# Moving a rotation, the query's partners and a weight split in the local stage, and one gate's modulation into the feed-forward stage

## What was changed

In the local stage the fourth key's rotation moves from piece 30 to piece 26 of VectorE's order, and the query's rotation from piece 40 (`PIECES // 2 + KD` with 64 pieces) to 36. ScalarE sends the query's partners after job 12 instead of job 8. ScalarE splits a weight one job earlier where the next job is a key job. The eight columns of the modulation for G_FFN leave the local stage (48 pieces and 6 groups instead of 64 and 8): their 16 pieces are loaded, weighed and summed in the feed-forward stage, one for every second up-projection job, with eight 128x1 matmuls ahead of the last up-projection job.

```diff
--- before.py
+++ after.py
@@ -1267,7 +1267,7 @@
     NQ = REACH
     BANKS = 6
     WM = 5
-    MOD1, MOD2 = G_MIX, MOD_CHUNKS
+    MOD1, MOD2 = G_MIX, G_FFN
     GROUPS = (MOD2 - MOD1) * P // BANK
     PER = BANK // P
     with ExitStack() as ctx:
@@ -1333,7 +1333,7 @@
                 last_job[c - 1] = j
 
         PIECES = KD * GROUPS
-        FIRST_SUM, ROTATE_AT = 2 * KH, (0, 4, 16, 30)
+        FIRST_SUM, ROTATE_AT, Q_ROTATE_AT, PARTNERS_AT = 2 * KH, (0, 4, 16, 26), 36, 2 * KH + 4
         sums_at = {FIRST_SUM + (len(jobs) - FIRST_SUM) * (g + 1) // GROUPS - 1: g for g in range(GROUPS)}
         block_ctx = ExitStack()
         block = block_ctx.enter_context(nc.Block())
@@ -1507,15 +1507,16 @@
                     if c >= 2:
                         act.wait_ge(rotated, c - 1)
                     partners(partner[:, c % 2, :], k[:, c, :], part_in[c % 2])
-                if j == 2 * KH:
-                    act.wait_ge(evac, j)
+                if j == PARTNERS_AT:
+                    act.wait_ge(evac, 2 * KH)
                     act.wait_ge(rotated, KH)
                     partners(q_partner, q, qp_in)
                 for c in range(ring.slots, len(order)):
                     if last_job[c - ring.slots] == j:
                         ring.load(act, c, d["w_in"][order[c]], j + 1)
 
-                while split < len(order) and last_job[split - ring.slots] < j:
+                long_next = j + 1 < len(jobs) and jobs[j + 1][0] == "k"
+                while split < len(order) and last_job[split - ring.slots] < j + long_next:
                     ring.split_hi(act, split)
                     split += 1
 
@@ -1597,7 +1598,7 @@
             for n in range(PIECES):
                 if n in ROTATE_AT:
                     rotate(ROTATE_AT.index(n))
-                if n == PIECES // 2 + KD:
+                if n == Q_ROTATE_AT:
                     dve.wait_ge(qp_in, 64)
                     tt(q_rot[:, :, :], q[:, :, :], mine(cos), ALU.mult).then_inc(rot_step, 1)
                     tt(q_partner[:, :, :], q_partner[:, :, :], mine(sin), ALU.mult).then_inc(rot_step, 1)
@@ -2143,6 +2144,8 @@
     BANKS = 8
     N = 2 * FF_CHUNKS
     BY_VECTOR = KD - 2
+    WM, GATE_GROUPS, GATE_AT, GATE_COL = 4, KD * P // BANK, 1, 384
+    PIECES, PER = KD * GATE_GROUPS, BANK // P
     with ExitStack() as ctx:
         sb, ps, sem, sems = scope(nc, ctx, "up")
         ring = core.ring
@@ -2152,6 +2155,7 @@
         out, sq = sb("out", [P, KD, OWN]), sb("sq", [P, KD, OWN])
         out_rs, eps = sb("out_rs", [P, OWN]), sb("eps", [P, 1])
         gain, table_ahead = sb("gain", [P, KD]), sb("table_ahead", [P, 1])
+        wm, gate_sum, ones = sb("wm", [P, WM, BANK]), sb("gate_sum", [P, GATE_GROUPS, BANK]), sb("ones", [P, 1])
         acc = ps("acc", [P, BANKS, BANK])
         corec, branch, x1, norm_col, rs = core.corec, core.branch, core.x1, core.col, core.rs_mix
 
@@ -2163,8 +2167,10 @@
             sem(n) for n in ("out_mm", "evac", "squared", "ms_done", "eps_set", "rooted", "rs_done", "gained", "scaled", "final"))
         pool_scaled, pool_final = sem("pool_scaled"), sem("pool_final")
         mix_inverse, x1_whole = sem("mix_inverse"), sem("x1_whole")
+        wm_in = [sem(f"wm_in{m}") for m in range(WM)]
+        ones_set, gate_step, gate_mm, gate_sums = (sem(n) for n in ("ones_set", "gate_step", "gate_mm", "gate_sums"))
         out_order = [(N + n) % BANKS for n in range(KD)]
-        MS_BANK = out_order[0]
+        MS_BANK, GATE_BANK = out_order[0], (N - 1) % BANKS
         block_ctx = ExitStack()
         block = block_ctx.enter_context(nc.Block())
         col = lambda name, c: vec[:, VEC[name] + c:VEC[name] + c + 1]
@@ -2183,8 +2189,17 @@
 
         @block.sync
         def _(sp):
+            def load_gate(n):
+
+                g, kk = divmod(n, KD)
+                if n >= WM:
+                    sp.wait_ge(gate_step, n - WM + 1)
+                sp.dma_start(wm[:, n % WM, :], d["w_mod"][:, kk // (KD // 2), kk % (KD // 2), ds(P * G_FFN + BANK * g, BANK)]).then_inc(wm_in[n % WM], 16)
+
             for c in range(S, N):
                 ring.load(sp, base + c, d["w_up"][c])
+                if c % 2 == 0 and 0 <= c // 2 - S // 2 - 1 < PIECES:
+                    load_gate(c // 2 - S // 2 - 1)
 
             for k in range(S):
                 ring.load(sp, base + N + k, d["w_down"][k].rearrange("p (n c) -> p n c", c=P))
@@ -2200,9 +2215,10 @@
 
         @block.gpsimd
         def _(pool):
+            pool.memset(eps[:, :], RMS_EPS).then_inc(eps_set, 1)
+            pool.memset(ones[:, :], 1.0).then_inc(ones_set, 1)
             for c in range(base + S - 2, base + N + S - 2):
                 ring.split_lo(pool, c)
-            pool.memset(eps[:, :], RMS_EPS).then_inc(eps_set, 1)
             for k in range(S - 2, FF_CHUNKS):
                 ring.split_lo(pool, below + k)
             finish(pool, nc.gpsimd, range(BY_VECTOR, KD), pool_scaled, pool_final)
@@ -2227,6 +2243,12 @@
                 for k in range(KD):
                     last = step(c, k)
                 last.then_inc(mm_done, 1)
+                if c == N - 2:
+                    pe.wait_ge(ones_set, 1)
+                    pe.wait_ge(gate_step, PIECES)
+                    for n in range(KD):
+                        last = nc.tensor.matmul(acc[:, GATE_BANK, GATE_COL + n:GATE_COL + n + 1], gate_sum[:, n // PER, ds(P * (n % PER), P)], ones[:, :], start=True, stop=True)
+                    last.then_inc(gate_mm, 1)
             for k in range(FF_CHUNKS):
                 pe.wait_ge(ring.ready, below + k + 1)
                 pe.wait_ge(hid_lo, k + 1)
@@ -2320,10 +2342,24 @@
                     dve.wait_ge(normed, KD)
                 nc.vector.tensor_tensor(x1[:, n, :], x1[:, n, :], rs[:, 0, :], ALU.mult).then_inc(x1_whole, 1)
 
+            def weigh(n):
+
+                out = gate_sum[:, n // KD, :]
+                dve.wait_ge(wm_in[n % WM], 16 * (n // WM) + 16)
+                if n % KD == 0:
+                    nc.vector.tensor_scalar(out, wm[:, n % WM, :], core.cond[:, n % KD, 0:1], None, ALU.mult).then_inc(gate_step, 1)
+                else:
+                    dve.wait_ge(gate_step, n)
+                    nc.vector.scalar_tensor_tensor(out, wm[:, n % WM, :], core.cond[:, n % KD, 0:1], out, ALU.mult, ALU.add).then_inc(gate_step, 1)
+
             for c in range(N):
                 o, x = conv[:, c % 4, :], acc[:, c % BANKS, :]
                 dve.wait_ge(centre, c + 1)
                 nc.vector.scalar_tensor_tensor(o, x[:, 0:OWN], col("ff_w0", c), o, ALU.mult, ALU.add).then_inc(conv_step, 1)
+                if c == N - 1:
+                    dve.wait_ge(gate_mm, 1)
+                    nc.vector.tensor_tensor(mod[:, G_FFN:G_FFN + KD, 0], acc[:, GATE_BANK, GATE_COL:GATE_COL + KD], vec[:, VEC["b_mod"] + G_FFN:VEC["b_mod"] + G_FFN + KD], ALU.add
+                                            ).then_inc(gate_sums, 1)
                 dve.wait_ge(conv_step, c + 1)
                 nc.vector.scalar_tensor_tensor(o, x[:, 2:OWN + 2], col("ff_w2", c), o, ALU.mult, ALU.add).then_inc(conv_done, 1)
                 if WHOLE_AT <= c < WHOLE_AT + KD:
@@ -2337,9 +2373,12 @@
                     if k >= 2:
                         dve.wait_ge(hid_lo, k - 1)
                     nc.vector.tensor_tensor(hid[:, k % 2, :], conv[:, (c - 1) % 4, :], conv[:, c % 4, :], ALU.mult).then_inc(hid_done, 1)
+                elif 0 <= c // 2 - S // 2 - 1 - GATE_AT < PIECES:
+                    weigh(c // 2 - S // 2 - 1 - GATE_AT)
             low(FF_CHUNKS - 2)
             low(FF_CHUNKS - 1)
             dve.wait_ge(hid_lo, FF_CHUNKS)
+            dve.wait_ge(gate_sums, 1)
             nc.vector.tensor_tensor(gain[:, :], mod[:, G_FFN:G_FFN + KD, 0], vec[:, VEC["ffn_post"]:VEC["ffn_post"] + KD], ALU.mult).then_inc(gained, 1)
             dve.wait_ge(rooted, 1)
             nc.vector.reciprocal(out_rs[:, :], out_rs[:, :]).then_inc(rs_done, 1)
```

## The program it belongs to

```python
D_MODEL, SEQ, CTX_LEN, N_HEADS, HEAD_DIM, D_FF = 1024, 2048, 256, 8, 64, 2816

def rmsnorm(x, g):
    xf = x.astype(jnp.float32)
    y = xf * lax.rsqrt(jnp.mean(xf * xf, axis=-1, keepdims=True) + RMS_EPS)
    return (y * g.astype(jnp.float32)).astype(x.dtype)

def adaln(cvec, w, b, n_chunks):
    m = (jax.nn.silu(cvec) @ w + b)[:, None, :]
    return jnp.split(m, n_chunks, axis=-1)

def modulate(x, shift, scale):
    return x * (1 + scale) + shift

def dwconv(u, w, b):
    pad = CONV_WIDTH // 2
    L = u.shape[1]
    up = jnp.pad(u, ((0, 0), (pad, pad), (0, 0)))
    return sum(up[:, j:j + L] * w[j] for j in range(CONV_WIDTH)) + b

# axial_rope(t): in each half of a head, (u1, u2) -> (u1*cos - u2*sin, u2*cos + u1*sin)

def conv_ffn(h, w_up, conv_w, conv_b, w_down):
    u = dwconv(h @ w_up, conv_w, conv_b)
    a, val = jnp.split(u, 2, axis=-1)
    return (jax.nn.gelu(a) * val) @ w_down

# reference(...), one layer
sh_mix, sc_mix, g_mix, sh_ffn, sc_ffn, g_ffn = adaln(c, w_mod, b_mod, 6)
...
hc = modulate(rmsnorm(ctx, norm_mix_pre), ctx_mod[0], ctx_mod[1])
k_c, v_c = jnp.split(hc @ w_in[:, D_ATTN:3 * D_ATTN] + b_in[D_ATTN:3 * D_ATTN], 2, axis=-1)
h = modulate(rmsnorm(x, norm_mix_pre), sh_mix, sc_mix)
q, k, v, hy, gl = split_proj(h @ w_in + b_in)
y_na = neighbourhood_attention(axial_rope(q), axial_rope(k), v, q, k_c, v_c, na_rpb)
y_hy = hyena_branch(hy, ...)
x = x + g_mix * rmsnorm(merge_branches(y_na, y_hy, gl, w_o_na, w_o_hy, w_out), norm_mix_post)
h = modulate(rmsnorm(x, norm_ffn_pre), sh_ffn, sc_ffn)
x = x + g_ffn * rmsnorm(conv_ffn(h, ffn_w_up, ffn_conv_w, ffn_conv_b, ffn_w_down), norm_ffn_post)
```

## The kernel as it stood

| | |
|---|---|
| time, median of 3 runs | 953.03 us (950.68 to 1002.87) |
| profiled execution | 952.33 us, span 950.5 us on its slowest core |
| spans of the cores | 934.5 to 950.5 us |
| busy in the span | PE 89%, DVE 70%, ACT 43%, POOL 42% |
| mean granted TensorE clock | 0.928 to 0.965, by core |
| HBM read, written | 119.00 MB, 5.77 MB |

### Its profile

How to read it: one execution, slowest core, us unless ns; L and a number is a source line. 1 busy time by engine, 2 the same in 40 slices (tenths; PEclk the granted TensorE clock), 3 DMA queues, 4 the chain that set the end, 5 groups by cost and what they waited for, 6 DMA issues and landing times. The chain is left out here.

```text
span 950.5 us, 12956 instructions; the slowest of 8 cores (934.5 to 950.5 us)
## 1 busy us (share of the span) xinstructions
PE 843.9 (89%) x4890; PEld 696.9 (73%) x4890; DVE 669.1 (70%) x1002; ACT 405.0 (43%) x674; POOL 401.6 (42%) x199
## 2 busy tenths in 40 slices
PE   3567999999997999988899979798996999999994
PEld 0145777777775666656598979577895999999994
DVE  5638598897985899999599587793705499675003
ACT  3545656555651332220252111473334656566332
POOL 3335404012020167877224220540541688787981
PEclk9959999999999999999999989899886788899998
DMA  8953131130213534127527887343541454565551
GB/s 228 305 170 82 44 87 37 36 98 23 67 44 92 199 89 130 51 66 237 176 64 220 253 230 220 112 145 119 170 134 44 139 173 158 175 179 182 186 164 45
DMA packets 53766, 127.66 MB, mean 134 GB/s; under 512 B 6185, under 2 KB 11953, under 8 KB 53704
## 3 DMA queue, kind: packets, MB, share of 16 engines
q1 hardware_dynamic: 44786, 105.21, 36.6%
q10 hardware_dynamic: 8918, 21.62, 7.4%
HBM read 119.00 MB, written 5.77 MB: 131 GB/s over the span
## 5 line engine op out<-in xcount | busy, mean ns | idle before, releaser
L1260 POOL TENSOR_TENSOR ring_w_lo<-ring_w_raw,ring_w_hi 128x1024 fp32r<-128x1024 f32 x74 | 180.3, 2448 | 93.3 <-ACT ring_w_hi L1255 92.6
L317 POOL TENSOR_TENSOR front_xsum<-front_xsum,front_sq 128x512 f32<-128x512 f32 (+1 forms) x35 | 47.0, 1342 | 172.7 <-ACT front_sq L501 168.8
L133 PE MATMUL front_bank<-front_act_hi,front_w_hi 128*128 128x512 f32 x256 | 110.8, 433 | 9.9 <-DVE front_act_lo L685 9.9
L133 PE MATMUL up_acc<-ffn_hi,ring_w_hi 128*128 128x258 f32 x352 | 105.3, 299 | 7.0 <-DVE ffn_lo L2308 5.7
L1255 ACT ACTIVATE ring_w_hi<-ring_w_raw 128x1024 fp32r<-128x1024 f32 x74 | 78.0, 1057 | 73.6 <-DMA ring_w_raw<-in_w_up 33.6
L134 PE MATMUL up_acc<-ffn_lo,ring_w_hi 128*128 128x258 f32 x352 | 104.9, 298 | 0.0
L135 PE MATMUL up_acc<-ffn_hi,ring_w_lo 128*128 128x258 f32 x352 | 104.9, 298 | 0.0
L135 PE MATMUL front_bank<-front_act_hi,front_w_lo 128*128 128x512 f32 x256 | 101.3, 396 | 0.0
L134 PE MATMUL front_bank<-front_act_lo,front_w_hi 128*128 128x512 f32 x256 | 101.2, 395 | 0.0
L133 PEld LDWEIGHTS up_acc<-ffn_hi,ring_w_hi 128*128 128x128 f32 x352 | 73.8, 210 | 7.6 <-issue 6.2
L1018 PE MATMUL hy_own<-hy_x_own,hy_w_own 128*128 128x260 f32 x320 | 73.4, 383 | 3.9 <-DMA hy_w_own<-in_w_in 3.8
(11 more groups left out here) (339 smaller groups left out, 2182.6 us busy)
## 6 DMA issues: line engine op xcount, KB each, us to landing
ring_w_raw<-in_w_up SPq DMA_DIRECT2D x44, 512.0 KB, 3.5
loc_wm_and_sum<-in_w_mod SPq DMA_DIRECT2D x64, 256.0 KB, 4.2
ring_w_raw<-in_w_down SPq DMA_DIRECT2D x22, 512.0 KB, 3.7
hy_w_own<-in_w_in ACTq DMA_DIRECT2D x18, 512.0 KB, 3.6
front_wm<-in_w_mod SPq DMA_DIRECT2D x8, 1024.0 KB, 16.7
x_group<-in_x SPq DMA_DIRECT2D x24, 256.0 KB, 4.3
front_w_raw<-in_w_in SPq DMA_DIRECT2D x8, 512.0 KB, 15.6
loc_w_raw<-in_w_in ACTq DMA_DIRECT2D x8, 512.0 KB, 5.5
```

Of the source, the lines that this page charges most:

```text
L133: nc.tensor.matmul(out, w_hi, x_hi, start=first, stop=False)
L317: nc.gpsimd.tensor_tensor(out, out, sq[:, k % 2, 0:width(g)], ALU.add).then_inc(x_used, 1)
L1260: self.nc.gpsimd.tensor_tensor(self.lo[:, slot, :, :], self.raw[:, slot, :, :] if there is None else there, self.hi[:, slot, :, :].bitcast ...
```

## Measured

New time over old: 1.0155, so slower.

The changed kernel took 972.16 us against 951.96 us, medians of four runs each. The ratio is 1.0155, with a 95% interval of 1.0078 to 1.0231: slower, by about 15 us. Any of these kernels has executions in a slower state now and then, and the ratio is formed without them, from 973.83 and 960.16 us of the changed kernel against 950.68, 953.03 and 950.89 us.

What follows compares the result with a forecast made beforehand. TensorE was taken to set the end, held in the local stage by orders in other engines. A gain of 15 us there, less 1.8 us for small matmuls, gave net 13 us from about 952: 939.5 us, range 932 to 947.

Steps and rivals of the forecast that it cites:

- The local stage: Local stage: values start near 531.2 us, TensorE done at 582.2 against VectorE's closing addition at 597.21 before; a gain of 15 us.
- ScalarE's wait for the last key's rotation: Local stage: ScalarE waits before sending the query's partners, free only at 556.97 us; value tiles stay in six banks meanwhile.
- the bank stall: Local stage: TensorE stands 5.1 us while value tiles hold their banks; after the change no such stall was expected.
- VectorE's 48 pieces would be through in time: Local stage: VectorE finishes its 48 pieces by the time TensorE is done with the stage, at 582.2 us.
- The eight small matmuls that reappear in the feed-forward stage: Between two up-projection jobs: the two modulation groups saved in the local stage return as matmuls, 2 x 0.9 = 1.8 us back.
- VectorE in the up-projection: At 780 to 800 us VectorE is full (19.35 of 20 us), but would lag, not stall TensorE, with eight banks behind.
- a weighing was priced at 0.8 us: Up-projection: the sixteen gate pieces were put at some 0.8 us each on VectorE.
- The strongest way to a slower kernel: Up-projection: gate pieces near 3 us, VectorE 25 us behind, ScalarE's splits wait, TensorE stands; about 974 us; over 2% slower 0.03.
- Traffic: Up-projection: the gate pieces' 4 MB land beside a TensorE that is full; no separate cost was given.
- part of the gain may be lost to a lower clock elsewhere: Anywhere outside the local stage's stall: a lowered clock may take part of the gain; no size given.

## Afterwards

### Why the prediction was wrong

The main cause: in the up-projection VectorE had no room for the sixteen weighings of the last gate's rows, and its lateness reaches TensorE by two ways. The kernel was predicted at 939.5 us, 13 us faster, and was about 15 us slower (ratio 1.0155). With fourteen of the sixteen weighings left out, and all their loads kept, with eight buffers, the kernel took 942.11 us, a ratio of 0.9883 to the kernel before, and the up-projection went from 153.9 to 135.7 us. So all of the change but the weighings gains 11 us, not far from the 13 that were forecast. Stage times here are medians of four cores that were never granted a clock of 0.81.

- **The local stage: right, with a sum that holds for one core.** It was said that ScalarE's wait for the last key's rotation costs TensorE a stall over full banks, and that the stage would gain 15 us. The stage went from 129.1 to 119.0 us in the median of the four cores, and on the core from which the sum was made from 133.6 to 118.4 us, 15.2 us. The term was true for that core and half too large again for the others, where TensorE's waits had been shorter before (the bank stall 4.2 us on core 5, against 5.1).
- **What was not seen there:** the stall's end was put down to the changed order alone (last key's rotation earlier, query's partners later, a weight split earlier). That VectorE's 48 pieces would be through in time was said, but not that its 64 would hold TensorE. With the changed order alone the local stage took 129.8 us, since TensorE then waited 7.6 us for VectorE's 64 pieces at its modulation groups; with sixteen pieces moved out alone it took 127.6 us, with the bank stall at 5.7 us. Two limits lay nearly at the same height, and only both edits together gain.
- **The eight small matmuls that reappear in the feed-forward stage: small, as said.** They were priced at 1.8 us. With all but two weighings out, the up-projection took 135.7 us against 132.0 before; these 3.7 us hold the matmuls and whatever else the loads and the two weighings cost.
- **VectorE in the up-projection: the step that failed.** It was said that VectorE, at 19.35 of 20 us in the stretch from 780 us, would only lag, with eight banks and loose stretches behind it, and not stall TensorE. In the sum the weighings stood at nothing; taking out fourteen of them and SyncE's wait for them brought 18.2 us of the up-projection back (153.9 to 135.7). Two things were wrong with this. First, a weighing was priced at 0.8 us, its lone time, 12.8 us for sixteen; they took 19.6 to 22.5 us, 1.2 to 1.4 us each. Second, and this weighs more, the banks are not what lateness runs into. Weighings of 8 columns in place of 512, with eight buffers, kept to the forecast price (10.9 to 13.1 us for sixteen), and the up-projection still took 142.9 us, 7.2 us more than with two weighings. With the full weighings and eight buffers, so that SyncE waits for VectorE nowhere, ScalarE waited 46.3 us (13.9 before) for VectorE's product `up_hid`, and ScalarE also makes the weights' high halves: the splits came late, GpSimd's low halves came late, and TensorE waited 11.3 us for them (3.4 before). VectorE was busy 19.39 of 20 us, and the up-projection took 148.0 us.
- **A path that the prediction did not have: SyncE's order.** A gate load waits until VectorE has weighed a buffer, and up-projection weights stand behind it. SyncE waited 73.0 us on one core for VectorE (57.2 and 15.8), where it had waited for TensorE alone. Eight buffers in place of four took this away and brought the up-projection from 153.9 to 148.0 us, the kernel to 959.38 us. The whole kernel's times do not show a step of this size, as the changed kernel's lie between 960.16 and 973.83 us. With weighings of 8 columns instead of 512, the same step went from 151.4 to 142.9 us, and the kernel from 961.54 to 951.05 us.
- **The strongest way to a slower kernel: right in its path, too large in its price, and near the time by luck.** It was named: weighings that meet GpSimd's subtractions take near 3 us, VectorE falls 25 us behind, ScalarE's splits wait for it; about 974 us, with a chance of 0.03 for slower by over 2%. The path is the one measured, though SyncE's share in it was not named. But the weighings took 1.2 to 1.4 us in the mean (the longest 2.9). And the median of 972.16 us lies between two runs in which cores 0 and 1 had a mean granted clock of 0.90; the one run without that took 960.16 us. The trace of before held what should have weighed more: on VectorE the same 128x256 product took 2.41 us beside a GpSimd at work and 0.42 us after the last of GpSimd's four subtractions had ended (core 2; start us, us):

```profile
781.07 10.31 POOL L1260 TENSOR_TENSOR ring_w_lo<-ring_w_raw,ring_w_hi 128x1024 fp32r<-128x1024 f32 x4 [2.68 <-ACT ring_w_hi L1255]
781.64 2.41 DVE L2339 TENSOR_TENSOR up_hid<-up_conv 128x256 f32<-128x256 f32 x1
...
791.80 0.42 DVE L2339 TENSOR_TENSOR up_hid<-up_conv 128x256 f32<-128x256 f32 x1
```

- **Traffic: no cause.** With twelve of the sixteen gate loads left out, 3 MB less, and every weighing kept, the up-projection took 148.5 us, the same as with all loads and eight buffers (148.0).

Two parts of the 21.9 us are so shown apart, taken out in this order: 5.9 us by SyncE's order, and 12.3 us by VectorE's time (148.0 to 135.7). In another order the shares would differ, since SyncE's wait is itself a wait for VectorE. The remaining 3.7 us were not split further. It was also said that part of the gain may be lost to a lower clock elsewhere. That came true, and is inside these numbers: on core 5 TensorE was granted a mean of 0.83 in the stretches 780 to 800 and 820 to 840 us of the changed kernel, where it was busy for 16.39 and 17.17 of 20 us; before, these were granted 1.00.

Why a weighing can cost far more than its lone time, even a narrow one, is seen in one timeline of core 4, with eight buffers and weighings of 8 columns:

```profile
802.07 0.22 DVE L2356 SCALAR_TENSOR_TENSOR up_gate_sum<-up_wm,cond,up_gate_sum 128x8 f32<-128x8 f32 x1
...
803.11 0.41 DVE L2336 TENSOR_TENSOR hid_lo<-up_hid,hid_hi 128x256 fp32r<-128x256 f32 x1
...
803.62 10.01 POOL L1260 TENSOR_TENSOR ring_w_lo<-ring_w_raw,ring_w_hi 128x1024 fp32r<-128x1024 f32 x4 [2.67 <-ACT ring_w_hi L1255]
803.66 2.63 DVE L2378 TENSOR_TENSOR up_hid<-up_conv 128x256 f32<-128x256 f32 x1
...
806.72 0.48 DVE L2367 SCALAR_TENSOR_TENSOR up_conv<-up_acc,vec,up_conv 128x256 f32<-128x256 f32 x1
807.12 1.46 DVE L2356 SCALAR_TENSOR_TENSOR up_gate_sum<-up_wm,cond,up_gate_sum 128x8 f32<-128x8 f32 x1
```

While GpSimd stands still, the weighing takes 0.22 us and the 128x256 subtraction 0.41; beside GpSimd's subtractions the same weighing takes 1.46 us and a 128x256 product 2.63, which is about one GpSimd subtraction (10.01 us for four). The convolution step, which reads one operand from PSUM, keeps its 0.48 us. The Trainium skill, "SBUF — State Buffer", section "Who interferes with whom", states that a VectorE instruction with two SBUF inputs contends with a GpSimd instruction that reads SBUF, and that the later of the two blocks. The trace agrees: the weighing and the product, with two SBUF inputs each, are the two that grow. So beside a busy GpSimd the number of such instructions counts, and their width less than their lone times say: weighings 64 times narrower still took 10.9 to 13.1 us in all, against 18.8 to 21.0 us, both with eight buffers.

### What to carry to other kernels

Work moved to an engine is priced by what the same kind of instruction costs in the stretch where it lands, not by its lone time, and then followed to whoever waits for that engine: VectorE, busy for 16.9 to 19.4 of every 20 us from 760 to 840 us on core 4 before, with GpSimd at work beside it, had no place for sixteen more instructions. Before a load is put into a queue, look at what stands behind it: a load that waits for a slow consumer turns that consumer's lag into a lag of everything after it, and more buffers take that away. And where one wait is removed, look for the next limit at the same height; here two edits were worth minus 0.7 and 1.5 us alone and 10.1 us together.

### What was not expected of the hardware

A scalar_tensor_tensor of 128x8 took 0.22 us beside an idle GpSimd and up to 2.4 us beside a busy one; one of 128x512 took 0.75 and up to 2.8 us. In the mean on core 4, with four buffers, they took 0.81 and 1.40 us: 64 times fewer columns saved two fifths of the time.

The granted clock of 0.81 stood on cores 0 and 1 of the changed kernel's profile for 301 and 291 us, and on cores 2 and 3 of the profile of before for 153 us each, while the other two cores of the same die showed none of it. The seven other profiles show it on no core. The Trainium skill, "TensorE: Matmul & The Clock Gate", part 1, tells of a current limiter that takes the whole die to 13/16 of the clock, which is this level; in these records it took two cores of the four, and the measurement decides.
